# Six token tiles a layer instead of five in a two-layer encoder trunk, with its first weight and x loads reordered

## The diff under test

Each layer has six tiles (288, 256, 256, 384, 512, 384): the first two, 416 and 384 tokens, and 384 tokens more (1,184 in all) become four. The first three tiles, 800 tokens, are now turned by TensorE. In layer 0 tiles 0 and 1 go through blocks 0 and 1 as a pair, tile 2 follows with blocks 0 and 1, and then all three share block 2 and block 3. The third tile's x waits until the last of the six chunks of block 0's weights has landed, and the fourth tile's x until block 1's have. The roots of the first tile move from GpSimd to ScalarE (Ln and Exp), and its copies after the transposes from ScalarE to VectorE. The weights of a block that came in two loads come in three. The row of gains is loaded from ScalarE's queue and not from SyncE's. The tiles of normalised x and of y lie at offsets of one buffer each and are reused after two tiles.

```diff
@@ -18,7 +18,8 @@
 HALO = 32
 T = TOK + HALO
 SUB = 128
-WIDTHS = (416, 384, 384, 512, 384)
+WIDTHS = (288, 256, 256, 384, 512, 384)
+NF = 3
 NT = len(WIDTHS)
 KC = D // 128
 NJ = 4
...
@@ -59,6 +60,10 @@
 PARTS = [parts_of(i) for i in range(NT)]
 
 
+XS_AT = (0, 288, 544, 800, 0, 512, 0, 288, 544, 800, 0, 512)
+Y_AT = (512, 0, 256, 512, 0, 512, 0, 512, 0, 512, 0, 512)
+
+
 def out_parts(l, i):
 
     return [p for p in range(len(PARTS[i])) if l == 0 or PARTS[i][p][2] is not None]
...
@@ -71,7 +76,12 @@
 
 def by_pe(l, i):
 
-    return l == 0 and i < 2
+    return l == 0 and i < NF
+
+
+def root_before(l, i):
+
+    return (l, i) == (0, 0)
 
 
 def blocks_of(l, i):
...
@@ -96,8 +106,9 @@
     due = []
     blocks_left = [True]
     tiles = [(l, i) for l in range(DEPTH) for i in range(NT)]
-    blocks = [(0, j, i) for j in range(NJ) for i in range(2)]
-    blocks += [(l, j, i) for l, i in tiles[2:] for j in blocks_of(l, i)]
+    blocks = [(0, 0, 0), (0, 0, 1), (0, 1, 0), (0, 1, 1), (0, 0, 2), (0, 1, 2)]
+    blocks += [(0, j, i) for j in range(2, NJ) for i in range(NF)]
+    blocks += [(l, j, i) for l, i in tiles[NF:] for j in blocks_of(l, i)]
     following = [blocks[n + 1:n + 2] for n in range(len(blocks))]
 
     def put(*stages):
...
@@ -193,18 +204,17 @@
 
         put(("PQ", 0, p, i), ("PR", 0, p, i), ("XT", 0, p, i))
 
-    def first_block():
+    def first_pair():
 
         group(("AC", 0, 0, 0))
-        put(("TR", 0, 0, 1))
+        put(("TR", 0, 0, 1), ("WP", 0, 0, 0), ("WP", 0, 0, 1))
         group(("AH", 0, 0, 0))
-        put(("TR", 0, 1, 1), ("WP", 0, 0, 0), ("WP", 0, 0, 1), ("AT", 0, 0, 0))
-        group(("BZ", 0, 0, 0))
-        put(("TR", 0, 2, 1))
+        put(("TR", 0, 1, 1), ("AT", 0, 0, 0))
         group(("BU", 0, 0, 0))
         put(*[("UH",) + b for b in following.pop(0)])
         group(("AC", 0, 0, 1))
         group(("AH", 0, 0, 1))
+        group(("BZ", 0, 0, 0))
         group(("BP", 0, 0, 0))
         put(("AT", 0, 0, 1))
         group(("BU", 0, 0, 1))
...
@@ -213,48 +223,72 @@
         put(*[("UH",) + b for b in following.pop(0)])
         group(("BP", 0, 0, 1))
         group(("AZ", 0, 0, 1))
+        group(("AB", 0, 0, 0))
         put(("WP", 0, 1, 0), ("WP", 0, 1, 1))
-        group(("AB", 0, 0, 0))
         group(("AB", 0, 0, 1))
 
+    def pair(j, parts, at):
+
+        for n, p in enumerate(parts):
+            norm(*p, at + 3 * n)
+        group(("BU", 0, j, 0))
+        put(*[("UH",) + b for b in following.pop(0)])
+        group(("AC", 0, j, 0))
+        group(("AH", 0, j, 0))
+        put(("AT", 0, j, 0))
+        group(("AC", 0, j, 1))
+        group(("AH", 0, j, 1))
+        group(("BZ", 0, j, 0))
+        group(("BP", 0, j, 0))
+        put(("AT", 0, j, 1))
+        group(("BU", 0, j, 1))
+        group(("BZ", 0, j, 1))
+        group(("AZ", 0, j, 0))
+        put(*[("UH",) + b for b in following.pop(0)])
+        group(("BP", 0, j, 1))
+        group(("AZ", 0, j, 1))
+        group(("AB", 0, j, 0))
+        group(("AB", 0, j, 1))
+
     put(("LX", 0, 0, 0), ("LX", 0, 0, 1), ("UH",) + blocks[0])
-    put(("GB", 0, 0, 0), ("WM", 0, 24, 0))
+    put(("GB", 0, 0, 0), ("WM", 0, 20, 0))
     early(1, 0)
     early(0, 0)
-    put(("LQ", 0, Q_C, 0), ("LQ", 0, Q_H, 0))
+    put(("LQ", 0, Q_C, 0), ("LU", 0, 0, 0), ("LQ", 0, Q_H, 0), ("LQ", 0, Q_ZB, 0))
+    put(("TR", 0, 1, 0), ("WM", 0, 8, 0))
     early(2, 0)
-    early(3, 0)
-    put(("TR", 0, 1, 0), ("WM", 0, 10, 0), ("TR", 0, 0, 0), ("WM", 0, 16, 0), ("LU", 0, 0, 0), ("LP", 0, 0, 0))
+    put(("TR", 0, 0, 0), ("WM", 0, 14, 0))
     early(0, 1)
-    put(("TR", 0, 2, 0), ("WM", 0, 12, 0), ("TR", 0, 3, 0), ("WM", 0, 24, 0), ("LQ", 0, Q_ZB, 0))
+    put(("TR", 0, 2, 0), ("WM", 0, 24, 0), ("LP", 0, 0, 0), ("LQ", 0, Q_Z, 0))
     early(1, 1)
-    put(("LQ", 0, Q_Z, 0), ("LQ", 0, Q_B, 0))
-    early(2, 1)
-    put(("LU", 0, 1, 0), ("LP", 0, 1, 0), ("LW", 0, 1, 0))
-    due.append([7, ("LU", 0, 2, 0)])
-    due.append([8, ("LW", 0, 2, 0)])
-    due.append([13, ("LU", 0, 3, 0)])
-    due.append([13, ("LW", 0, 3, 0)])
-    due.append([14, ("LO", 0, 0, 0)])
-    due.append([17, ("LO", 0, 1, 0)])
-    third = norms_of(0, 2)
-    out = out_of(0, 0)
-    put(("LX", 0, 0, 2), ("LG", 0, 1, 0))
-    first_block()
-    for j in range(1, NJ):
-        block(0, j, 0, [], third[j - 2] if j >= 2 else [])
-        block(0, j, 1, out[0:3] if j == NJ - 1 else [], third[2] if j == NJ - 1 else [], first=True,
-              maps=(0, j + 1) if j < NJ - 1 else None)
-    put(("LX", 0, 0, 3), ("LX", 0, 0, 4))
-    for n in range(2, len(tiles)):
+    put(("WS", 0, 0, 0), ("LQ", 0, Q_B, 0), ("LU", 0, 1, 0), ("LP", 0, 1, 0), ("LW", 0, 1, 0))
+    due.append([8, ("LU", 0, 2, 0)])
+    due.append([9, ("LW", 0, 2, 0)])
+    due.append([14, ("LU", 0, 3, 0)])
+    due.append([15, ("LW", 0, 3, 0)])
+    due.append([19, ("LO", 0, 0, 0)])
+    due.append([22, ("LO", 0, 1, 0)])
+    next_parts = norms_of(0, NF)
+    out = [out_of(0, i) for i in range(NF)]
+    put(("LX", 0, 0, 2), ("LX", 0, 0, 3), ("LG", 0, 1, 0))
+    first_pair()
+    pair(1, [(0, p, 2) for p in range(len(PARTS[2]))], 3)
+    block(0, 0, 2, [], [])
+    block(0, 1, 2, [], [], maps=(0, 2))
+    pair(2, next_parts[0], 5)
+    block(0, 2, 2, [], next_parts[1], maps=(0, 3))
+    pair(3, next_parts[2], 1)
+    block(0, 3, 2, out[0][0:3], [], first=True)
+    put(("LX", 0, 0, 4), ("LX", 0, 0, 5))
+    for n in range(NF, len(tiles)):
         l, i = tiles[n]
         pre = norms_of(*(tiles[n + 1] if n + 1 < len(tiles) else (DEPTH, 0)))
         oms = out_of(*tiles[n - 1])
         left = []
-        if n == 2:
-            share = [out[3:7], oms[0:2], oms[2:4], oms[4:6]]
+        if n == NF:
+            share = [out[0][3:5] + out[1][0:2], out[1][2:4], out[2][0:2], out[2][2:4]]
         elif n == NT + 1:
-            share = [[], oms[0:2], oms[2:4], oms[4:6]]
+            share = [[], [], oms[0:2], oms[2:4]]
         elif n == len(tiles) - 1:
             share, left = [oms[0:2], oms[2:4], oms[4:6], []], oms[6:8]
         elif len(oms) > 6:
...
@@ -454,10 +492,12 @@
             return xh_sb[:, :] if slot is None else x_sb[:, slot, :]
 
         def xs_of(l, i):
-            return xs_sb[(l * NT + i) % 3]
+            at = XS_AT[l * NT + i]
+            return xs_sb[:, :, at:at + WIDTHS[i]]
 
         def y_of(l, i):
-            return y_sb[(l * NT + i) % 2]
+            at = Y_AT[l * NT + i]
+            return y_sb[:, :, at:at + WIDTHS[i]]
 
         def bank_of(s):
             return banks[(nG[s] - 1) % NB]
...
@@ -559,14 +603,14 @@
                     kind, l, p, i = s
                     if kind == "LX":
                         if i == 2:
-                            e.wait_ge(d_wa[1], 16)
-                        if i == 0:
-                            e.dma_start(out=grow_of, in_=gains[0, 0, 0:1, :]).then_inc(d_grow, 16)
-                        for p in ((1, 0, 2, 3) if i == 0 else range(len(PARTS[i]))):
+                            e.wait_ge(d_w0[Q_B], 16)
+                        if i == 3:
+                            e.wait_ge(d_we[1], 16)
+                        for p in ((1, 0, 2) if i == 0 else range(len(PARTS[i]))):
                             slot = PARTS[i][p][2]
                             at = 0 if slot is None else HALO + SUB * slot
                             e.dma_start(out=x_of(p, i), in_=x_in[at:at + PARTS[i][p][1], :]).then_inc(d_x[i][p], 16)
-                        if i == 0:
+                        if i == 1:
                             e.dma_start(out=par_sb[:], in_=par[:, :]).then_inc(d_par, 16)
                     elif kind == "LG" and p == 0:
                         e.wait_ge(xt_done, max(nXT[t] for t in turned if t[1] == l - 1))
...
@@ -578,8 +622,8 @@
                     elif kind == "XT" and not by_pe(l, i):
                         at, rows, _ = PARTS[i][p]
                         e.wait_ge(xt_done, nXT[s])
-                        if l * NT + i >= 3:
-                            pl, pi = before(l, i, 3)
+                        if l * NT + i > NF:
+                            pl, pi = before(l, i, 2)
                             e.wait_ge(group_done, nG[("AB", pl, blocks_of(pl, pi)[-1], pi)])
                         e.dma_start_transpose(out=xs_of(l, i)[:, :, at:at + rows],
                                               in_=xt_sb[nXT[s] % 2][0:rows, :]).then_inc(turn_of(s)[0], 16)
...
@@ -615,11 +659,13 @@
                         e.wait_ge(d_wa[j], 16 * (l + (j > 0)))
                     elif q == Q_ZB:
                         e.wait_ge(d_wc[j], 16 * (l + (j > 0)))
+                    elif q == Q_Z:
+                        e.wait_ge(d_we[j], 16 * (l + (j > 0)))
 
                 def wait_part(l, p, i):
 
                     if by_pe(l, i):
-                        e.wait_ge(xs_copied, nTR[("TR", l, p, i)])
+                        e.wait_ge(*copied_by(("TR", l, p, i)))
                     else:
```

(61 more changed lines are left out.)

## What the kernel has to compute

```
def reference(x, pre_norm, w_in, conv_w, conv_b, w_pool, pool_scale, w_out, post_norm):
    A = CONV_WIDTH_CH                                   # 512; D_MODEL 1024, DEPTH 2, SEQ 8192, BATCH 2
    for l in range(DEPTH):
        hn = rmsnorm(x, pre_norm[l])
        proj = jnp.einsum('bsd,dc->bsc', hn, w_in[l])   # 1024 -> 3072
        b_a, c_a, h_a, z_a = (proj[..., n * A:(n + 1) * A] for n in range(4))
        u_b = proj[..., 4 * A:4 * A + P]                # P = 512
        z_b = proj[..., 4 * A + P:4 * A + 2 * P]
        y_a = b_a * causal_depthwise_conv3(c_a * h_a, conv_w[l], conv_b[l])
        y_a = y_a * jax.nn.silu(z_a)
        y_b = multiscale_pool(u_b, w_pool[l], pool_scale[l]) * jax.nn.silu(z_b)
        out = jnp.einsum('bsc,cd->bsd', jnp.concatenate([y_a, y_b], axis=-1), w_out[l])
        x = x + rmsnorm(out, post_norm[l])
    return x
```

## The kernel as it stood

| | |
|---|---|
| median of 3 runs | 479.26 us |
| lowest, highest of the 3 | 478.72, 572.49 us |
| the profiled execution's own time | 478.87 us |
| its span in the profile (cores: 476.2 to 477.3) | 477.3 us |
| granted TensorE clock, mean of each core | 0.996 to 0.999 |
| busy share: TensorE, VectorE, ScalarE, GpSimd | 98%, 70%, 42%, 41% |
| projections (line 643) | 1920 matmuls, 345.1 us busy |
| output products (line 737) | 504 matmuls, 117.6 us busy |
| chain that ended last: TensorE | 94% |

### Profiler output for the unedited kernel

One profiled execution on the slowest core, in us unless ns is written; L12 is line 12 of the kernel. 1 busy time (PEld: TensorE's weight loads), 2 busy tenths in 40 slices (PEclk: granted clock), 3 DMA queues, 4 the chain that ended last, 5 costly groups with the idle time before them and its releaser, 6 DMA issues.

```text
span 477.3 us, 9731 instructions; the slowest of 8 cores (476.2 to 477.3 us)
## 1 busy us (share of the span) xinstructions
PE 466.9 (98%) x2690; PEld 256.6 (54%) x2690; DVE 332.3 (70%) x495; ACT 202.2 (42%) x438; POOL 193.5 (41%) x358
## 2 busy tenths in 40 slices
PE   7999999999999999999999999999999999999995
PEld 4855555555554444555555565555555444455552
DVE  3465677869776776777677778768677567666766
ACT  5653444444434442654344434334443433333335
POOL 3734333564624452453244335425543343232120
PEclk9999999999999999999999999999999999999999
DMA  7899996391100004133979377212321022101114
GB/s 214 160 155 215 213 171 105 101 266 33 24 2 22 23 2 88 30 67 60 155 128 145 68 130 131 69 49 67 89 69 45 22 66 68 46 0 46 44 45 177
DMA packets 37927, 43.09 MB, mean 90 GB/s; under 512 B 29137, under 2 KB 29265, under 8 KB 37362
## 3 DMA queue, kind: packets, MB, share of 16 engines
q0 software_dynamic: 4752, 17.04, 22.7%
q1 hardware_dynamic: 33122, 25.43, 19.2%
HBM read 44.23 MB, written 8.39 MB: 110 GB/s over the span
## 4 chain that ended last, share of the span: by engine, by line
PE 94%; DMA 1%; issue 1%; ACT 1%; POOL 1%; DVE 1%; DVEq 0%; SPq 0%; ACTq 0%; POOLq 0%
PE bank L643 69%; PE bank L737 23%; DMA xh_sb<-x_in 1%; PE bank L659 1%; PE bank L697 1%; PE bank L670 1%; DVE xt L867 0%; ACT sz L803 0%; POOL pre L1034 0%; ACT squares L758 0%; POOL pre L1037 0%; PE bank L716 0%; POOL win L1008 0%; PE bank L638 0%; ACT xs L763 0%
## 5 line engine op out<-in xcount | busy, mean ns | idle before, releaser
L643 PE MATMUL bank<-xs,win 128*128 128x384 bf16 (+5 forms) x1920 | 345.1, 337 | 1.0 <-ACT xs L763 0.7
L643 PEld LDWEIGHTS bank<-xs,win 128*128 128x128 bf16 x1920 | 186.6, 98 | 149.7 <-issue 2.1
L737 PE MATMUL bank<-wout,y 128*128 128x512 bf16 x504 | 117.6, 379 | 0.0
L1092 POOL TENSOR_TENSOR y<-c,sz 128x384 bf16<-128x384 f32 (+2 forms) x40 | 43.8, 1094 | 153.2 <-DVE c L898 135.5
L737 PEld LDWEIGHTS bank<-wout,y 128*128 128x128 bf16 x504 | 49.3, 98 | 55.0
L966 DVE TENSOR_TENSOR og<-bank,gpost 128x512 f32<-128x512 f32 x63 | 43.1, 688 | 50.1 <-ACT squares L820 49.3
L781 ACT ACTIVATE c<-ch,par_sb 128x384 f32<-128x384 f32 (+2 forms) x40 | 29.2, 730 | 110.7 <-DVE ch L880 110.6
L820 ACT ACTIVATE squares<-bank 128x512 bf16<-128x512 f32 x63 | 37.5, 595 | 81.8 <-PE bank L737 81.5
L891 DVE SCALAR_TENSOR_TENSOR c<-ch,par_sb,c 128x384 f32<-128x384 f32 (+2 forms) x80 | 51.5, 644 | 21.0 <-ACT c L781 16.8
L867 DVE SCALAR_TENSOR_TENSOR xt<-x_sb,pre,gpre 128x1024 bf16<-128x1024 f32 x32 | 41.0, 1282 | 10.4 <-POOL pre L1037 6.8
L803 ACT ACTIVATE sz<-bank 128x384 f32<-128x384 f32 (+2 forms) x80 | 39.5, 503 | 14.2 <-PE bank L643 14.1
(11 more groups left out here) (66 smaller groups left out, 235.2 us busy)
## 6 DMA issues: line engine op xcount, KB each, us to landing
x_sb<-x_in SPq DMA_DIRECT2D x16, 512.0 KB, 9.1
o<-x_sb SPq DMA_DIRECT2D x15, 512.0 KB, 2.6
win<-w_in POOLq DMA_DIRECT2D x7, 768.0 KB, 13.7
wout<-w_out POOLq DMA_DIRECT2D x4, 1024.0 KB, 23.3
win<-w_in POOLq DMA_DIRECT2D x7, 512.0 KB, 9.3
win<-w_in POOLq DMA_DIRECT2D x5, 256.0 KB, 6.5
og<-w_u POOLq DMA_DIRECT2D x4, 256.0 KB, 9.1
gpost<-gains SPq DMA_DIRECT2D x2, 512.0 KB, 12.6
```

Of the source, the lines that this page charges most:

```text
L643: mm = e.matmul(b[:, f:w], lhsT=win_sb[j][:, q, k, :], rhs=xs_of(l, i)[:, k, f:w], start=(k == 0), stop=(k == KC - 1))
L737: mm = e.matmul(bank[0:rows, :], lhsT=y_of(l, i)[:, k, at:at + rows], rhs=wout_sb[:, h, k, :], start=(k == order[0]), stop=(k == order[-1]))
L1092: e.tensor_tensor(out=y_of(l, i)[:, b, fo:w], in0=c_sb[n % 2][:, fo:w], in1=sz_sb[z % 3][:, fo:w], op=ALU.mult).then_inc(ya_done, 1)
```

## On the chip

Slower: a run takes 4.1% more time than it did.

The changed kernel took 498.44 us (median; 498.01 to 500.99), the kernel before beside it 479.20 us: a ratio of 1.041, 95% interval 1.0382 to 1.0438. It is 19.2 us slower, where 2.2 us faster was forecast. One execution of the kernel before took 572.49 us, in a slow state that a program can meet whatever its kernel, and the ratio leaves it out.

The account below looks back on a forecast made before the run. TensorE, 98% busy, was taken as the bound. Start -3.4, copy wait -0.6, added matmuls +1.0, wait for weights +1.5 and small waits in the first pair -0.7 gave -2.2, or 477.0 us, range 473.5 to 480.5.

Parts of the forecast that it names:

- TensorE is the bound, so the start and the waits count.: Whole kernel: TensorE 98% busy, so projections' start, their waits for weights and what smaller tiles add decide the time.
- Start 3.4 us earlier: Kernel start: first projection at 16.1 us instead of 19.40, through a three-part tile, ScalarE roots and an earlier first weight chunk.
- 384 more matmuls cost 1.0 us: Smaller tiles: 8 more blocks of 48 matmuls, each adding about 2.5 ns that doesn't scale with columns, 1.0 us in all.
- New wait of 1.5 us for block 1's weights: First pair's end: block 1's weights wanted near 29 us but expected near 31 us, so 1.5 us of waiting.
- VectorE stays below TensorE's pace at 256.: Smaller tiles: VectorE, 640 ns an operation at 384 columns, was claimed to stay below TensorE's pace at 256; no cost added.
- The strongest way to the other side, 481.5 us,: Block 1's weights land no earlier than before, at 34.9 us; TensorE stands about 6 us instead of 1.5, giving 481.5 us.

## Review

### Why the prediction was wrong

The main cause of the 19.2 us is that TensorE stood in the first 100 us, where it works in a fixed order: four waits of 4.4, 2.9, 3.1 and 4.1 us, for stages whose place in that order had no slack left. Work at half speed behind these waits cost some 4 to 5 us more: with filler matmuls inside the same four waits, and nothing else changed, the kernel took 493.0 us and not 498.4, and 3.7 of these 5.4 us had come by the end of the first 800 tokens. Three stages put elsewhere in the order brought it to 489.0 us. The first 800 tokens ended 18.7 us later than before the change; the four waits (14.3 us), half-speed work (about 5.4 by the clock), the start (3.0 earlier) and 192 more matmuls (0.5) make 17.2 of it, and 1.5 us is not placed.

- **"TensorE is the bound, so the start and the waits count."** Right. Its busy time changed by 0.6 us only.
- **Start 3.4 us earlier.** About right in size, 16.40 against 19.40 us, 3.0 us, and partly by luck: the forecast counted the way of x through ScalarE, VectorE and TensorE, and TensorE's last 1.6 us before the start were a wait for the first weight chunk. The step that failed is that it was added to the sum as if all that follows moved up with it. The pooling map's 32 KB load, needed right after the first projection, was asked for behind three weight chunks and a load of w_u and landed at 22.1 us. Before the change it had landed at 20.7 us, and TensorE reached it at 23.03 us, behind two projections and two transposes; the new order also put it behind the first projection and one transpose, a projection earlier than it had stood. So the earlier start ended in a wait of 4.4 us for it. With this load alone put in front of the weights, issued at 2.1 and not at 13.5 us, the kernel took 493.9 us, 4.6 us less.
- **384 more matmuls cost 1.0 us.** It agrees with what was measured, but isn't isolated: behind the first 104 us, with 192 of the 384 more (0.5 us), one new wait of 1.3 us and 0.9 us less left to do of the first phase at the mark, the changed kernel lost 1.0 us. The Trainium skill, page "TensorE: Matmul & The Clock Gate", section "Back-to-back issue gap", puts the gap of single matmuls at N / 2.4 plus 2.5 ns for a warm array, N being the columns. In the trace eight matmuls of 256 columns take 0.87 us, 109 ns each, which agrees; the same section's figure for a stream of weight loads and matmuls, about 131 ns at 512 columns, does not, as sixteen of 512 columns took 3.45 us, 216 ns each.
- **New wait of 1.5 us for block 1's weights.** This step failed in kind: TensorE never waited for them. The forecast rests on a misread row. It took 36.02 us as block 1's first use of C and H before the change, 1.1 us behind their landing at 34.90; the stretch that begins at 36.02 opens with block 0's last two projections and block 1's U, and as C's product was copied at 41.71 us, its matmuls began at about 40.4, 5.5 us behind the landing. With the map's load in front block 1 began 6 us earlier than in the changed kernel (30.4 against 36.5 us, on these two kernels' profiled cores), C about 0.9 us later, and TensorE still did not wait for them. Whether they would have been there at 29 us, as the forecast wanted them, no run shows. The queue of weights was priced and the other stages of the shorter blocks were not.
- **"VectorE stays below TensorE's pace at 256."** This is the step that missed most. It compared average pace, and VectorE's busy time did not exceed TensorE's: 12.5 and 15.3 us in the stretches of 20 us from 60 and from 80. What counted was the time from one stage to the next. Eight matmuls of 256 columns last 0.87 us where eight of 384 lasted 1.30. The third tile's transposes were new on TensorE (before the change DMA turned that tile) and stood three projections behind its squares; the square, the root on GpSimd (behind a copy that waited for VectorE) and the scaling take longer than three times 0.87 us, and TensorE stood 2.9 and 3.1 us. From the start of the square to the transpose it was 6.0 us for the first of the two. Block 3's map copies stood behind two ScalarE instructions that waited 2.3 us for GpSimd's y and 2.2 us for VectorE, and TensorE stood 4.1 us. With the transposes behind the pair the kernel took 494.7 us, 3.8 less; with the map copies earlier 495.8 us, 2.6 less.
- **The strongest way to the other side, 481.5 us,** again named the weights alone, and held nothing for the clock. The clock was at 1.00 for the whole stretch from 20 to 100 us before the change, and at 0.50 from 20 to 25 us after it. The Trainium skill, same page, section "Terms", gives the penalty as the time at the lower clock times what is missing from full rate; for the 11 us of work that is 5.5 us. The filled kernel won 5.4, but only 3.7 of it by the end of the first 800 tokens, so the trace agrees within 2 us.

What stays open: 8 to 10 us over the kernel before remain with all three stages moved. With fillers in the waits left (487.2 us), TensorE still waited 4.7 us behind its first projection, against 1.0 before the change, for copies, transposes and GpSimd's y; fillers stood in 3.4 us more, and about 1.8 us went to half speed behind the wait for y. Whether these waits come from the length of the dependent chain or from VectorE's amount of work in blocks 2 and 3 was not separated: with the transposes moved about 2.5 of 5.9 us of waiting came back, with the map copies moved 2.8 of 4.1, so not all of the loss is a matter of where a stage stands. Nor was the width of the tiles separated from what the change did beside it, the third tile's transposes on TensorE and the map products one projection earlier; no run has the old widths with either. The kernel's slowest core also differs from run to run, so single cores' traces size the clock's share only within a few us.

### What to carry to other kernels

When tiles shrink in a kernel whose engines follow one fixed order, each distance counted in stages shrinks in time as well. List, for every stage that TensorE waits on, the chain in front of it in us, and compare it with the number of matmul groups between, at the new length; busy shares don't show this. When the start is pulled forward, take every load of the first block, the small ones too, and ask when it landed before: that time need not move with the start (here the start came 3.0 us earlier and the load 1.4 us later). If a wait of some us can't be avoided, matmuls on constants inside it may be worth their place: they won 5.4 us in four waits of 2.9 to 4.4 us, and 1.75 us, not clear of noise, in shorter ones.

### What was not expected of the hardware

- A load of 32 KB issued at 13.46 us landed at about 22.1 us, 8.6 us later, behind four loads of 256 KB in the same queue; behind three it had taken 5.3 us. Issued at 2.1 us, ahead of them all, it took 8.2 us. It was early enough then, and what sets its time is open.
- The clock fell to 0.5 with waits of only 3 to 4.5 us in front, at three places of one run. With matmuls on constants in the same waits it stayed at 0.99 to 1.00 from 20 us on, and the kernel with more instructions was the faster one by 5.4 us.
- The same wait is not always followed by a lower clock. With all three stages moved and fillers in the waits left, all eight cores waited 1.9 us for GpSimd's y; four of them show a clock of 0.91 between 80 and 100 us and four show 1.00. In the changed kernel one core of the eight kept 1.00 from 20 to 30 us behind a wait of 2.5 us for the map, where the others, behind 2.7 to 4.4 us, fell to 0.63 to 0.83; and one kept 1.00 from 40 to 60 us where the others, with waits as long, show 0.91.
